# Expert stage: TensorE's branch moved from behind the fixed pair's product to behind the fourth chunk of the second dispatch

## The edit

The fixed pair's transposes and down product (`outputs(LEAN, 0)`) and the first four chunks of the second dispatch are placed ahead of TensorE's branch; chunks five to eight and all that follows stay behind it, in both plans. The other engines' programs are as they were.

```diff
-            def rest_of_slots(base):
-                pe.wait_ge(S("sel_ready"), 6 * L + 4)
-                for c in range(KC):
+            def rest_of_slots(base, chunks):
+                for c in chunks:
                     if c >= 4:
                         pe.wait_ge(S("xg_copied"), base + c - 3)
                     for s in range(2):
                         last = pe.matmul(bank[4 + c % 4][:, :], h_tok[:, s, c * P:(c + 1) * P], sel[:, s, FIXED_SLOTS:FIXED_SLOTS + 4 * P],
                                          start=(s == 0), stop=(s == 1))
                     last.then_inc(S("xg_done"), 1)
-                pe.wait_ge(S("xg_copied"), base + 8)
...
             def experts(plan):
                 nb = block_count(L, 0)
-                outputs(plan, 0)
-                rest_of_slots(12 * L + 2)
+                rest_of_slots(12 * L + 2, range(4, KC))
+                pe.wait_ge(S("xg_copied"), 12 * L + 10)
                 gates_turned(0, nb)
...
             gate_up(LEAN[0], xg[:, :, 0:FIXED_SLOTS], bank[0], (), 12 * L + 1).then_inc(S("gu_done"), 1)
+            outputs(LEAN, 0)
+            pe.wait_ge(S("sel_ready"), 6 * L + 4)
+            rest_of_slots(12 * L + 2, range(4))
             pe.wait_ge(S("flags_ready"), L + 1)
             either(pe, L, ("gu_done", "hid_done", "y_done", "gt_done"), experts, ("xg_done", 12 * L + 10, 2))
```

## The program it belongs to

```python
def moe_ffn(h, router_w, router_b, wg, wu, wd):
    x = h.reshape(b * length, d)                      # 256 tokens x 1024
    scores = jax.nn.sigmoid((x @ router_w).astype(F32))
    ...                                               # best group of 4, top 2 inside it
    gates = jnp.einsum('tk,tke->te', wts, jax.nn.one_hot(idx, N_EXPERTS, dtype=F32))
    y = jnp.zeros_like(x)
    for e in range(N_EXPERTS):
        he = jax.nn.silu(x @ wg[e]) * (x @ wu[e])     # FF = 512
        y = y + gates[:, e:e + 1] * (he @ wd[e])
    return y
```

## Where the time went without the edit

| what | value |
|---|---|
| time, median of 3 runs | 1027.69 us (1026.3 to 1031.57) |
| profiled execution's own time | 1022.87 us |
| its span | 1021.0 us |
| mean granted TensorE clock | 0.975 |
| TensorE matmuls busy (PE) | 942.7 us, 92% |
| weight loads busy (PEld) | 518.6 us, 51% |
| VectorE busy (DVE) | 288.5 us, 28% |
| ScalarE busy (ACT) | 231.6 us, 23% |
| HBM over the span | 292 GB/s |

### Profiler output for the unedited kernel

How to read it: one execution, slowest core, us unless ns; L and a number is a source line. 1 busy time by engine, 2 the same in 40 slices (tenths; PEclk the granted TensorE clock), 3 DMA queues, 4 the chain that set the end, 5 groups by cost and what they waited for, 6 DMA issues and landing times. The chain is left out here.

```text
span 1021.0 us, 15206 instructions
## 1 busy us (share of the span) xinstructions
PE 942.7 (92%) x6172; PEld 518.6 (51%) x6172; DVE 288.5 (28%) x743; ACT 231.6 (23%) x591; POOL 92.9 (9%) x134
## 2 busy tenths in 40 slices
PE   7999999987999898999999999999897999898896
PEld 3344457853333333335878766768764333233333
DVE  1001115356011001115333572565238011011015
ACT  2110045341211010013323431316222201010013
POOL 0020000030000000002000012421012000000000
PEclk9999999998999999999999989999899999899999
DMA  9979794086899999999567320222165989999992
GB/s 371 389 298 431 289 339 156 1 311 271 335 416 427 427 427 428 426 426 427 211 234 260 125 125 3 84 84 93 74 219 198 409 355 427 427 428 428 426 423 92
DMA packets 23312, 299.14 MB, mean 293 GB/s; under 512 B 2689, under 2 KB 2817, under 8 KB 5569
## 3 DMA queue, kind: packets, MB, share of 16 engines
q1 hardware_dynamic: 21744, 292.04, 69.8%
q0 software_dynamic: 1488, 6.03, 1.7%
HBM read 294.91 MB, written 3.15 MB: 292 GB/s over the span
## 5 line engine op out<-in xcount | busy, mean ns | idle before, releaser
L650 PE MATMUL bank<-ring,arena 128*32 128x512 f32 (+1 forms) x1216 | 199.2, 594 | 5.2 <-DMA ring<-slots 4.9
L650 PEld LDWEIGHTS bank<-ring,arena 128*32 128x32 f32 (+1 forms) x1216 | 60.6, 122 | 138.4 <-issue 129.1
L675 PE MATMUL bank<-ring,arena 128*32 128x512 f32 (+1 forms) x608 | 112.1, 667 | 19.5 <-DMA ring<-slots 13.0
L913 DVE TENSOR_TENSOR arena<-arena,bank 128x256 f32<-128x256 f32 x28 | 11.8, 421 | 290.4 <-ACT arena L774 290.4
L1095 PE MATMUL bank<-act_t,ring 128*128 128x256 f32 x384 | 87.8, 382 | 0.4 <-DVE act_t L510 0.4
L1755 PE MATMUL bank<-ring,act_t 128*128 128x512 f32 x192 | 86.2, 601 | 0.3 <-ACT act_t L1934 0.3
L1095 PEld LDWEIGHTS bank<-act_t,ring 128*128 128x128 f32 x384 | 71.1, 190 | 14.1 <-issue 4.2
L675 PEld LDWEIGHTS bank<-ring,arena 128*32 128x32 f32 (+1 forms) x608 | 30.5, 133 | 83.0 <-issue 67.4
L1755 PEld LDWEIGHTS bank<-ring,act_t 128*128 128x128 f32 x192 | 35.7, 191 | 47.0 <-issue 45.8
L1007 PE MATMUL bank<-act_t,ring 128*128 128x256 f32 x256 | 58.7, 387 | 0.8 <-ACT act_t L1487 0.8
L683 PE MATMUL bank<-arena 64*128 64x256 f32 x448 | 55.9, 389 | 3.0 <-ACTq L572 1.8
(11 more groups left out here) (337 smaller groups left out, 1121.2 us busy)
## 6 DMA issues: line engine op xcount, KB each, us to landing
ring<-slots SPq DMA_DIRECT2D x136, 2048.0 KB, 13.3
ring<-slots SPq DMA_DIRECT2D x8, 512.0 KB, 9.5
act_t<-x_t POOLq DMA_DIRECT2D x1, 1024.0 KB, 12.7
ring<-state POOLq DMA_DIRECT2D x1, 1024.0 KB, 5.4
out_st<-arena POOLq DMA_DIRECT2D x4, 256.0 KB, 2.8
out_y<-arena SPq DMA_DIRECT2D x4, 256.0 KB, 2.1
cst<-consts SPq DMA_DIRECT2D x1, 859.5 KB, 31.4
par<-params SPq DMA_DIRECT2D x1, 613.0 KB, 4.0
```

The source lines that it names most:

```text
L650: last = pe.matmul(bk[to:to + wide, :], x[:, 4 * m + c, wide * e:wide * e + wide], w[:, c, 512 * t:512 * t + 512], start=(m == 0 and c == ...
L675: last = pe.matmul(bank[3][to:to + wide, :], ht[:, col + wide * e:col + wide * e + wide], w[:, f, 512 * t:512 * t + 512], start=(f == 0), ...
```

## Expected

The stage was taken as bound by TensorE's order of work and, soon behind, the expert weight stream. Two layers at +0.5 us on 1027.69 gave about 1028.7 us, range 1023 to 1033 us.

## Timing with the edit

New time over old: 0.9853, so faster.

The kernel became faster: 1014.79 us, the median of 4 runs (1013.04 to 1015.94), beside 1029.63 us for the kernel before in the same comparison (1026.3 to 1033.44, 4 runs). The ratio is 0.9853, with a 95% interval of 0.9812 to 0.9895. The profiled execution took 1014.33 us, with a span of 1012.5 us and a mean granted TensorE clock of 0.981.

The account below looks back on a forecast made before the run.

Parts of the forecast that it names:

- 4.70 us of idle time in front of the transposes: Layer 1, before the transposes: about 1.2 us covered by a real dependency, 3.5 us the branch alone, which the change saves.
- TensorE's gain here counts: Before the next unit: TensorE's loss or gain reaches the end, since the weight stream pauses (share 0.84 over 29.80 us).
- earlier release of the pair's down slots: Weight stream: releasing the pair's down slots earlier is worth nothing, since the queue is already full.
- the new gap: Between fourth and fifth dispatch chunk: nothing else fills it; at the same 4.7 us each layer loses 1.2 us.
- the drain of issued matmuls: Dispatch: part of the branch handled while long matmuls drain, giving back about half, so a layer loses some 0.5 us.
- The sum: Whole kernel: two layers at +0.5 us give 1027.69 + 1.0, about 1028.7 us.
- the fall of the clock: Behind the old gap it cost 2.1 and 2.9 us; expected to move behind the new gap at about the same price.
- The outcome in which the clock stays up: Rival: a shorter new gap leaves the clock up, 5.0 us come back, about 1023.5 us; no chance of its own given.

## Review

### Why the prediction was wrong

**The main cause of the gain.** The forecast was 1028.7 us, in a range of 1023 to 1033 us, a loss of 0.5 us per layer; 1014.79 us were measured. TensorE's branch, which left TensorE idle for about 3.5 us per layer longer than the data needed, and whose idle gap brought the clock down for the work behind it, is hidden behind the fourth chunk of the second dispatch (the products that gather the tokens of all other experts): TensorE is given four chunks of long matmuls (6.9 us) and works through them while the branch is being taken. The runs show it step by step. With the branch behind the same down product but no chunk ahead of it, the gap is 4.11 and 4.55 us and the time is that of before (ratio 0.9998); with two chunks ahead it is 1.70 and 1.87 us (0.9952); with four it is 0.0 and 0.21 us (0.9853); and with no branch on TensorE at all the kernel is no faster than that (1015.45 us beside 1014.79; ratio 0.9903, the intervals overlap).

**How long the branch is.** The traces show when TensorE's sequencer begins to load the flag (rows of the source line that does it, PEldq: operation, count, shortest, median and longest ns, first and last start us, which are layer 0 and layer 1). The kernels are, in order, the one before, the branch behind the down product, behind two chunks, behind four chunks (the change), and the old place with five dummy matmuls ahead:

```profile
L565 PEldq TENSOR_LOAD <-flags x2: 310/401/492, 243.2 to 784.5; - x2
...
L565 PEldq TENSOR_LOAD <-flags x2: 315/401/487, 247.1 to 788.3; - x2
...
L565 PEldq TENSOR_LOAD <-flags x2: 311/398/486, 257.2 to 796.5; - x2
...
L565 PEldq TENSOR_LOAD <-flags x2: 311/401/491, 251.0 to 788.9; - x2
...
L565 PEldq TENSOR_LOAD <-flags x2: 314/400/487, 247.2 to 788.8; - x2
```

From there to the first matmul behind the branch it is, in layer 0 and layer 1, 7.5 and 7.4 us in the old place (250.68 and 791.91 us), 6.7 and 7.1 behind the down product (253.79 and 795.43), 7.2 and 7.4 behind two chunks (264.41 and 803.92), 6.9 and 7.1 behind four (257.9, which is 16 records of 0.43 us behind 251.01, and 795.95), and 7.9 and 7.1 behind the dummies (255.11 and 795.90). So the branch takes about 7 us wherever it stands. What differs is the work that TensorE has in hand when it begins: in layer 1, 787.21 - 784.5 = 2.7 us of the pair's product in the old place, 2.6 us of the down product, 5.5 us with two chunks and 6.8 us with four. The gap is the rest.

**What held.** That of the 4.70 us of idle time in front of the transposes only 1.2 belonged to the Silu and the multiply was right: the gap became 1.18 and 1.19 us. That TensorE's gain here counts, because the weight stream pauses until TensorE frees slots, held in the main: in layer 1 the DMA share in the following 29.80 us rose from 0.84 to 1.00. That an earlier release of the pair's down slots wouldn't help was not tried.

**The step that failed: the new gap.** The prediction said that the branch would open a gap of 4.7 us again between the fourth and the fifth chunk, that nothing else could fill it, and that the drain of issued matmuls would give back about half. The mechanism was named, its term was mis-sized: all of the gap was hidden, but for 0.0 and 0.21 us. A net loss of 0.5 us per layer was forecast; the idle time alone fell by 3.57 us in layer 0 and by 3.51 - 0.21 = 3.30 us in layer 1. The sum also slipped: with half of the branch's 4.7 us given back, 4.7 / 2 - 3.5 = -1.15 would have been left, a gain of 1.2 us per layer; the 0.5 us of loss come out only if the net loss of 1.2 us is halved. The reading that misled was to take the 4.7 us of the old gap as the price of the branch: it was what 2.7 us of earlier work had left of about 7.4. Behind the pair's product a matmul record lasts 7.07 / 64 = 0.11 us, so a given number of matmuls in hand is little time; in the dispatch it is 0.43 us.

The Trainium skill (page "TensorE: Matmul & The Clock Gate", section "Architectural detail: the array is 16× 32×32, not 1× 128×128") gives TensorE's queue as 64 instructions, which here would be 32 pairs of weight load and matmul. With that figure, an estimate of the whole branch is the drain time of the last 32 pairs plus the gap: 32 x 0.11 + 4.70 = 8.2 us in the old place; 3.64 + 4.11 = 7.8 and 3.64 + 4.55 = 8.2 us behind the down product; with two chunks 8 x 0.43 + 24 x 0.114 = 6.2, plus 1.70 and 1.87, 7.9 and 8.0 us; with four 16 x 0.43 + 16 x 0.114 = 8.7, plus 0.0 and 0.21 us. The traces agree with it only roughly: the measured branch is shorter, 6.7 to 7.9 us, because fewer than 32 pairs are left when it begins, about 2.7 / 0.11 = 25 in the old place and the 16 of the four chunks with the change. The depth itself no run here shows.

**The second step that failed: the clock.** The prediction let the fall of the clock move behind the new gap at the same price of 2.1 and 2.9 us. There was no gap to speak of, so nothing fell: the granted clock is 1.00 through transposes, down product and dispatch, which saved 2.70 us in layer 0 and 1.75 us in layer 1 (2.9 and 2.1 had been reckoned). That the fall follows idle time and not the branch as such was shown by five dummy matmuls ahead of the branch in its old place: the down product ran in 3.64 us in both layers instead of 6.09 and 5.14. The outcome in which the clock stays up was among the prediction's rivals, at 1023.5 us, but without the hidden branch.

**The sum.** Idle time 3.57 + 3.30 us and clock 2.70 + 1.75 us make 11.3 us between the two products of the two layers. Not all of that reached the end of its layer: with the stage earlier, TensorE waits longer for weights. TensorE's timeline of the kernel after, behind the next unit in layer 0:

```profile
282.72 3.65 PE L648 MATMUL bank<-ring,arena 128*64 128x512 f32 x16 [1.30 <-DMA ring<-slots]
287.47 3.65 PE L648 MATMUL bank<-ring,arena 128*64 128x512 f32 x16 [1.09 <-DMA ring<-slots]
```

From 280 to 480 us the DMA share is 1.00 before and 1.01 after, so the weight stream is full in both. TensorE's waits for weights from 280 to 470 us add up to 11.2 us, where they were 8.6, and of the 6.27 us of layer 0 some 3.4 are left when layer 1's product starts (776.13 us for 780.14, from products of layer 0 at 238.27 and 238.86).

The profiled executions differ by 1022.87 - 1014.33 = 8.5 us, the medians by 14.8 us with an interval of 10.8 to 19.4 (0.9812 and 0.9895 of 1029.63 us). The traces account for at most 11.3 us; whether the change gives more than that, the runs don't settle. The kernel before scatters by 1% (1021.04 to 1032.87 us in 28 runs), and its time goes with the mean granted clock (0.978 in the first of these two, 0.962 in the second). The kernels with the hidden branch scatter by 0.3 to 0.5% (1013.04 to 1015.94 us in 4 runs, and 1013.41 to 1018.07 us in 7 without any branch). Where the slower executions of the kernel before lose the clock, no trace shows; in the profiled execution of the kernel with two chunks ahead, 8 us were lost before the stage of layer 0, where the change does nothing. Beside the 28 runs, the kernel without TensorE's branch gains 1027.19 - 1015.45 = 11.7 us, which is nearer to what the traces give.

### What to carry to other kernels

A gap in front of an instruction behind a branch is only the part of the branch that earlier work didn't cover: read the durations of the instructions ahead of it before taking the gap for the branch's price. Put a run-time branch of TensorE behind long matmuls that don't depend on what the branch decides, here 6.9 us of them for a branch of about 7 us, and not in front of a wait; to find out how many are needed, move the branch chunk by chunk and read the gap. An idle gap of TensorE is to be priced together with the slower clock behind it, which here was a third to nearly a half of the gain in the stage (1.75 of 5.04 and 2.70 of 6.27 us).

### What the runs showed of the hardware that was not expected

- A branch left up to 4.75 us of idle time on TensorE, and it lasts longer than that, 6.7 to 7.9 us from the load of the flag: with two chunks (3.4 us) of matmuls ahead of it 1.70 and 1.87 us were still exposed, and four chunks (6.9 us) were all but enough (0.0 and 0.21 us).
- An instruction fetch falls into the time of the branch. In the DMA view cut to half-microsecond windows, one packet of an instruction queue lies between 789.0 and 789.5 us in the kernel before (transposes at 791.91) and one between 793.5 and 794.0 us in the kernel after (fifth chunk at 795.95); queue, kind, packets, MB, share, before and then after:

```profile
q8 instruction: 1, 0.02, 11.0%
```

```profile
q8 instruction: 1, 0.02, 12.2%
```

  The other kernels with a branch show the same in layer 1: a packet between 793.0 and 793.5 us with the branch behind the down product (first matmul behind it at 795.43), between 801.5 and 802.0 with two chunks ahead (803.92), and between 793.0 and 793.5 with the dummies (795.90). Each is about 2 to 3 us ahead of the restart. Without TensorE's branch no packet of this queue lies between 783 and 803 us, and the queue carries 49 packets in all instead of 52. The weight stream is at a DMA share of 1.01 at that time. Loading the flag and its register operations take 0.6 to 0.8 us of the branch in the kernel before (784.5 to 785.1 us in layer 1, 243.2 to 244.0 in layer 0); how the rest divides between the jump and this fetch was not tried. The Trainium skill (page "Runtime: NRT & Kernel Launch", section "Instruction fetch mechanics") says that a taken branch whose target lies outside the two pages in hand forces a fetch by DMA before execution can go on; the packet ahead of each of these restarts agrees with it.
- The clock's fall is not the same behind every gap. In the one profiled execution of the kernel with two chunks ahead, it stayed at 1.00 behind 1.70 us of idle time in layer 0; behind 1.87 us in layer 1 it fell to a mean of 0.86 over the rest of the dispatch, as these windows show (stretch, us, busy time of PE, PEld, DVE, ACT and POOL, granted clock, DMA share, GB/s):

```profile
264.40:275.00 10.60, 10.57 (x24) 4.48 (x24) 0.00 (x0) 2.98 (x5) 0.00 (x0) 1.00 1.01 430
...
803.90:816.20 12.30, 12.26 (x24) 5.07 (x24) 0.00 (x0) 2.99 (x5) 0.00 (x0) 0.86 1.01 429
```
